# Seven block products in place of eight in the gate-and-up part of a two-layer encoder step

### Which function is being tuned?

```python
def swiglu(h, w_gate, w_up, w_down):
    return (jax.nn.silu(h @ w_gate) * (h @ w_up)) @ w_down
```

### What does the change do?

Steps 0 and 1 stay as they are. In the other twenty the product of the two weight tiles with the activations is taken as a product of 2 by 2 blocks with seven block products (Winograd's form) in place of eight. The weights are cut into a11, a12 (gate, first and second half of the 1,024 features) and a21, a22 (up). The tokens are cut into two groups of 576, and each group into two quarters of 288 tokens; b11, b12 are the first and second quarter of each group for the first 512 features, b21, b22 for the second. The products, in PE's order:

| k | weights | activations | sum it goes to | |
|---|---|---|---|---|
| 0 | a11 | b11 | y | then copied as "a" |
| 1 | s1 = a21 + a22 | t1 = b12 - b11 | z | then copied as "d" |
| 2 | s2 = s1 - a11 | t2 = b22 - t1 | y | then copied as "b" |
| 3 | a12 | b21 | x | a + x is the first gate half |
| 4 | s3 = a11 - a21 | t3 = t2 - b11 | y | d + y is the second up half |
| 5 | s4 = a12 - s2 | b22 | z | b + z is the second gate half |
| 6 | a22 | t4 = b21 - t2 | y | y is the first up half |

One product is 2 groups x 4 feature tiles x 3 = 24 matmuls of 288 columns. The activation sums t1 to t4 are formed once for each stage, by operations of 576 columns (4 on ACT and 16 on DVE for the sums, then 16 high parts on ACT and 8 low parts each on DVE and POOL), and lie where `c.y` was; the weight sums are formed on POOL in `w_raw` for every step. Each of the seven weight blocks (128 by 512) is split by ACT and DVE. The weights come in four transfers of 256 KB in place of two of 512 KB. A low half on POOL, a gate half, a middle half now have 576 columns.

```diff
+FORMS = ("a11", "s1", "s2", "a12", "s3", "s4", "a22")
+    def load(self, sp, u, names):          # u > 0
+            elif name == "a11":
+                sp.wait_ge(self.formed, 4 * (u - 1) + 3)
+            elif name == "a21":
+                sp.wait_ge(self.lo_split, N_FORMS * (u - 1) + 5)
+            elif name == "a12":
+                sp.wait_ge(self.formed, 4 * (u - 1) + 4)
+            else:
+                sp.wait_ge(self.lo_split, N_FORMS * (u - 1) + 7)
...
+    def products(self, pe, u, par, first=False):
+        for k, name in enumerate(FORMS):
+            pe.wait_ge(self.hi_ready, N_FORMS * u + k + 1)
+            pe.wait_ge(self.lo_split, N_FORMS * u + k + 1)
+            if k == 1:
+                if first:
+                    pe.wait_ge(self.mid_made, self.n_mid - 2)
+                else:
+                    pe.wait_ge(self.sum_read, 3 * u)
+            if k == 2:
+                pe.wait_ge(self.copied, 3 * u + 1)
+            if k == 4:
+                pe.wait_ge(self.copied, 3 * u + 3)
+            if k == 6:
+                pe.wait_ge(self.sum_read, 3 * u + 2)
+            for g in range(2):
+                for j in range(KD // 2):
+                    c.nc.tensor.matmul(out[:, g, 0:QW], wh, xh, start=begins, stop=False, ...)
+                    c.nc.tensor.matmul(out[:, g, 0:QW], wh, xl, start=False, stop=False, ...)
+                    mm = c.nc.tensor.matmul(out[:, g, 0:QW], wl, xh, start=False, stop=ends, ...)
...
+    def form(self, pool, u, n):
+            at_least(pool, self.lo_split, N_FORMS * (u - 1) + 6)
+            ins = g.tensor_tensor(raw("s1"), raw("a21"), raw("a22"), ALU.add)
+            pool.wait_ge(self.lo_split, N_FORMS * u + 2)
+            ins = g.tensor_tensor(raw("s2"), raw("s1"), raw("a11"), ALU.subtract)
+            ins = g.tensor_tensor(raw("s3"), raw("a11"), raw("a21"), ALU.subtract)
+            pool.wait_ge(self.lo_split, N_FORMS * u + 4)
+            ins = g.tensor_tensor(raw("s4"), raw("a12"), raw("s2"), ALU.subtract)
...
+    def scalar(self, act, mid_hi):         # ACT, one step
+            self.split_hi(act, u, 5)
+            if not first: self.silu(act, u - 1, 1 - par, 1)
+            self.copy(act, u, par, "a")
+            self.split_hi(act, u, 6)
+            if not first: self.high(act, mid_hi, u - 1, 1 - par, 0)
+            self.copy(act, u, par, "d")
+            self.split_hi(act, u + 1, 0)
+            if not first: self.high(act, mid_hi, u - 1, 1 - par, 1)
+            self.copy(act, u, par, "b")
+            self.split_hi(act, u + 1, 1)
+            self.split_hi(act, u + 1, 2)
+            self.silu(act, u, par, 0)
+            self.split_hi(act, u + 1, 3)
+            self.split_hi(act, u + 1, 4)
...
+    def vector(self, dve):                 # DVE, one step
+            if not first: self.middle_first(dve, u - 1, 1 - par)
+            self.split_lo(dve, u, 5)
+            if not first: self.middle_second(dve, u - 1, 1 - par)
+            self.split_lo(dve, u, 6)
+            self.split_lo(dve, u + 1, 0)
+            self.split_lo(dve, u + 1, 1)
+            self.gate_first(dve, u, par)       # + x, then * factor
+            self.split_lo(dve, u + 1, 2)
+            self.up_second(dve, u, par)
+            self.split_lo(dve, u + 1, 3)
+            self.gate_second(dve, u, par)      # + z, then * factor
+            self.split_lo(dve, u + 1, 4)
...
+    def gpsimd(self, pool, mid_hi, mid_lo):    # POOL, one step
+            self.form(pool, u, 4)
+            if not first: gate(u - 1, 1 - par, 1); low(u - 1, 1 - par, 0)
+            self.form(pool, u + 1, 1)
+            if not first: low(u - 1, 1 - par, 1)
+            self.form(pool, u + 1, 2)
+            gate(u, par, 0)
+            self.form(pool, u + 1, 3)
...
@@ stage_gate_up, DVE @@
+            split_next(dve, c.split_lo, 1)
+            seven.t_form(dve, range(0, 2))
+            if early:
+                combine(0, 0)
+            lead.factor(dve, 2)
+            scale(0, 2)
+            for b in range(1 if early else 0, BLOCKS):
+                combine(0, b)
+            seven.t_form(dve, range(2, 4))
+            seven.t_split_lo(dve, 0)
+            seven.vector_first(dve)            # split_lo of a11, s1, s2
+            scale(1, 0)
+            seven.t_split_lo(dve, 2)
+            scale(1, 1)
+            scale(1, 2)
+            seven.vector_second(dve)           # split_lo of a12, s3
+            for b in range(BLOCKS):
+                combine(1, b)
+            seven.vector(dve)
```

More of the change, by code:

```diff
@@ L1829, in _, with at_least @@
             lead.gpsimd(pool)
-def stage_gate_up(c, block, tag, s, mid_hi, mid_lo, post, pre, x_in, x_out, early, out=None):
+QW, HALF = T // 4, KD // 2 * P
+FORMS = ("a11", "s1", "s2", "a12", "s3", "s4", "a22")
+BLOCKS_OF = dict(a11="b11", s1="t1", s2="t2", a12="b21", s3="t3", s4="b22", a22="t4")
+SUMS_OF = dict(a11="y", s1="z", s2="y", a12="x", s3="y", s4="z", a22="y")
+N_FORMS = len(FORMS)
+def at_least(engine, semaphore, value):
+    if not isinstance(value, int) or value > 0:
+        engine.wait_ge(semaphore, value)
@@ L1837, in stage_gate_up @@
+def stage_gate_up(c, block, tag, s, mid_hi, mid_lo, post, pre, x_in, x_out, early, w, out=None):
     nc = c.nc
+    LEADING = 2
+    units, end = FT - LEADING, s + 2 * FT
     with ExitStack() as ctx:
-        gate = c.sbuf(tag + "_gate", [P, 3, BW], F32, ctx)
-        mid = c.sbuf(tag + "_mid", [P, 3, BW], F32, ctx)
-        bank = [c.psum(f"{tag}{b}", [P, 512], ctx) for b in range(8)]
+        pairs = [c.psum(f"{tag}{b}", [P, 2, 512], ctx) for b in range(4)]
+        bank = [pairs[b // 2][:, b % 2, :] for b in range(8)]
@@ L1871, in _ @@
             lead.sync(sp)
-            load_ring(c, sp, s, s + 2 * FT)
+            seven.sync(sp)
+            for j in range(2):
+                seven.raw_free(sp, j)
+                src = c.segment_of(end)[0][0][j, :, :]
+                row = (end + j) % 2
+                sp.dma_start(c.w_raw[:, row, 0:DOWN_K * P], src).then_inc(c.w_loaded[row], 16)
+            seven.counts_of_loads(sp)
+            for j in range(2, 4):
+                c.load_weights(sp, end + j)
         @block.tensor
@@ L1876, in product @@
             def product(i, j, b, hook=None):
-                if isinstance(i, int):
-                    hook = hook or lead.sums_late(pe, i, j, b)
-                if not (isinstance(i, int) and i == 0):
+                hook = hook or lead.sums_late(pe, i, j, b)
+                if i:
                     pe.wait_ge((scaled, mid_ready)[j], b - 2 + 3 * i)
@@ L1886, in first_step @@
                 product(0, j, b, hook)
-            def body(i, leading, last):
-                if leading and i == 0:
-                    lead.tensor(pe, first_step)
-                elif leading:
-                    for b in range(BLOCKS):
-                        for j in range(2):
-                            c.weights_split(pe, s + j, i)
-                            product(i, j, b)
-                else:
+            lead.tensor(pe, first_step)
+            for i in range(1, LEADING):
+                for b in range(BLOCKS):
@@ new lines, in high @@
+                nc.scalar.copy(mid_hi[:, i, blk(b)], mid[:, b, :]).then_inc(hi_ready, 1)
+            split_next(act, c.split_hi, 0)
+            seven.t_begin(act)
+            lead.root(act, 1 if early else 2)
+            split_next(act, c.split_hi, 1)
+            for b in range(BLOCKS):
+                if early and b == 2:
+                    high(0, 0)
+                    lead.root(act, 2)
+                silu(0, b)
+            for b in range(1 if early else 0, BLOCKS):
+                high(0, b)
@@ new lines, in _ @@
+            act.wait_ge(c.x_stored, 16 * c.x_stores)
+            seven.t_split_hi(act, 0)
+            seven.scalar_first(act)
+            seven.t_split_hi(act, 1)
+            seven.t_split_hi(act, 2)
+            for b in range(BLOCKS):
+                silu(1, b)
+            seven.split_hi(act, 0, 3)
+            seven.split_hi(act, 0, 4)
+            seven.t_split_hi(act, 3)
+            for b in range(BLOCKS):
+                high(1, b)
+            seven.scalar(act, mid_hi)
+            seven.counts_of_splits(act, seven.hi_ready, c.w_hi_ready)
@@ L1980, in _ @@
+            c.split_hi(act, end, 0, seven.product, N_FORMS * (units - 1) + 5)
+            seven.scalar_end(act, mid_hi)
+            c.split_hi(act, end + 1, 0, seven.product, N_FORMS * units)
         @block.gpsimd
@@ L1982, in _, with gated @@
             lead.gpsimd(pool)
-            def body(i):
+            def gated(i):
                 for b in range(BLOCKS):
```

439 lines of the change are left out of this document (351 added, 88 removed).

### Where does the old version spend its time?

The page is one execution under the profiler, slowest core; times in us unless marked ns, Lnnn a source line. Parts: engine busy times, 40 slices in busy tenths (PEclk is TensorE's granted clock), DMA queues, the critical chain, the costliest instruction groups (busy, mean ns, idle before and its releaser), DMA issues. The chain is left out here.

```text
span 3087.5 us, 46161 instructions
## 1 busy us (share of the span) xinstructions
PE 2965.9 (96%) x17674; PEld 1767.9 (57%) x17674; DVE 1396.1 (45%) x2154; ACT 915.0 (30%) x1727; POOL 800.2 (26%) x775
## 2 busy tenths in 40 slices
PE   7899999999999999799999999999879999999997
PEld 4565565666666666455565565555445666666664
DVE  6465337222222111879659659559572222221113
ACT  4232235222222111345325325325342222221111
POOL 2021104222222000537317307317233222221001
PEclk9999999999999999899999999999989999999998
DMA  3100223111111111310220220220141111111113
GB/s 124 53 28 22 29 72 133 41 48 42 47 48 49 47 47 46 133 62 25 68 65 23 70 69 18 76 63 16 66 143 44 44 48 41 48 45 52 47 56 114
DMA packets 78964, 178.28 MB, mean 58 GB/s; under 512 B 15216, under 2 KB 43504, under 8 KB 78704
## 3 DMA queue, kind: packets, MB, share of 16 engines
q1 hardware_dynamic: 78832, 176.50, 18.0%
HBM read 147.53 MB, written 28.94 MB: 57 GB/s over the span
## 5 line engine op out<-in xcount | busy, mean ns | idle before, releaser
L149 PE MATMUL f_gu<-x_hi,w_hi 128*128 128x384 f16 x2112 | 691.9, 328 | 12.0 <-DVE x_lo L635 9.4
L150 PE MATMUL f_gu<-x_lo,w_hi 128*128 128x384 f16 x2112 | 692.3, 328 | 0.0
L151 PE MATMUL f_gu<-x_hi,w_lo 128*128 128x384 f16 x2112 | 692.0, 328 | 0.0
L133 DVE SCALAR_TENSOR_TENSOR w_lo<-w_raw,w_hi 128x1024 f16<-128x1024 f32 (+1 forms) x151 | 201.0, 1331 | 373.5 <-ACT w_hi L122 373.5
L151 PE MATMUL f_dn<-f_mid_hi,w_lo 128*128 128x384 f16 x1056 | 344.2, 326 | 0.0
L150 PE MATMUL f_dn<-f_mid_lo,w_hi 128*128 128x384 f16 x1056 | 344.2, 326 | 0.0
L149 PE MATMUL f_dn<-f_mid_hi,w_hi 128*128 128x384 f16 x1056 | 344.2, 326 | 0.0
L149 PEld LDWEIGHTS f_gu<-x_hi,w_hi 128*128 128x128 f16 x2112 | 207.4, 98 | 155.8 <-DVE x_lo L635 9.8
L150 PEld LDWEIGHTS f_gu<-x_lo,w_hi 128*128 128x128 f16 x2112 | 207.4, 98 | 140.7 <-issue 7.3
L151 PEld LDWEIGHTS f_gu<-x_hi,w_lo 128*128 128x128 f16 x2112 | 207.6, 98 | 138.4 <-issue 2.9
L122 ACT ACTIVATE w_hi<-w_raw 128x1024 f16<-128x1024 f32 (+1 forms) x151 | 167.9, 1113 | 219.3 <-PE f_dn L151 194.1
(11 more groups left out here) (373 smaller groups left out, 5520.7 us busy)
## 6 DMA issues: line engine op xcount, KB each, us to landing
w_raw<-in_gate_up SPq DMA_DIRECT2D x88, 512.0 KB, 3.5
w_raw<-in_ssm_w SPq DMA_DIRECT2D x56, 512.0 KB, 3.6
w_raw<-in_down SPq DMA_DIRECT2D x32, 704.0 KB, 4.1
...
w_raw<-in_ab_w_in SPq DMA_DIRECT2D x18, 512.0 KB, 3.6
ss_state<-in_state SPq DMA_DIRECT2D x32, 256.0 KB, 3.8
out_new_state<-ss_state SPq DMA_DIRECT2D x32, 256.0 KB, 2.3
...
```

What stands on the lines that cost most here:

```text
L133: self.nc.vector.scalar_tensor_tensor(self.w_lo[:, u % 2, 0:cols], self.w_raw[:, u % 2, 0:cols], WSCALE, self.w_hi[:, u % 2, 0:cols], ALU. ...
L149: self.nc.tensor.matmul(out, wh, xh, start=(first and k == 0), stop=False)
L150: self.nc.tensor.matmul(out, wh, xl, start=False, stop=False)
L151: mm = self.nc.tensor.matmul(out, wl, xh, start=False, stop=(last and k == k_tiles - 1))
```

### How fast was the old version?

| | |
|---|---|
| time, 3 runs | 3,097.11 us median (3,095.83 to 3,098.27) |
| the profiled execution | span 3,087.5 us from its first to its last instruction; its time outside the span is not shown apart, and the median lies 9.6 us above the span |
| mean granted TensorE clock | 0.978 |
| PE / DVE / ACT / POOL busy | 2,965.9 (96%) / 1,396.1 (45%) / 915.0 (30%) / 800.2 (26%) us |
| weight loads (PEld) | 1,767.9 us, 17,674 of them |
| DMA | 178.28 MB, mean 58 GB/s |
| gate-and-up matmuls | 2,112 on each of L149, L150, L151 |

### Did it help?

The edit saved 1.8% of the run time.

The changed kernel took **3,039.4 us** (median of 4 runs, 3,037.7 to 3,040.1) where the kernel before took 3,096.5 beside it: a ratio of **0.9815** [0.9801, 0.9828], 1.85% faster. The forecast was 3,030 us, in a range of 3,012 to 3,070. The medians lie 57.1 us apart, the spans of the two profiled executions 50.5 us (3,087.5 and 3,037.0); the forecast had 66.8 us.

The account below looks back on a forecast made before the run. It took the gate-and-up part to be bound by the columns PE streams. Span 3,087.5 - 112.8 saved + 42.6 stage-start waits + 3.4 clock = 3,020.7, plus 9.6 to the median: 3,030 us, range 3,012 to 3,070.

Parts of the forecast that it names:

- the pitch: PE's spacing of matmuls in the steady gate-and-up steps: 0.1225 us at 288 columns, against 0.1625 at 384.
- the 112.8 us: PE time saved in the seven-product steps: 2.82 us in each of 40, from 23.40 to 20.58 us a step.
- the second term: Start of both gate-and-up stages: PE waits for the first products' inputs, 42.6 us plus 3.4 of lower clock.
- two long waits: PE in unit 0 waits for `combine` before product 1 and ACT's copy before product 2; 24.9 and 17.7 us lost per stage.
- The cover of 2.1 us: Steady step: `up_second` ends at 15.5 us, PE needs it for product 6 at 17.6, so PE does not wait.
- the held turn in each step: Rival, chance 0.20: a POOL operation holds the lock before late DVE operations, 1.06 us in some 38 steps, +40: 3,070.
- strict turns: Rival, chance 0.05: DVE and POOL never overlap in the steady step, 24.7 us a step, +165: 3,195.
- the loads not hidden: Rival, chance 0.02: a quarter of each weight load stands beside its matmul, pitch 0.1475, step 24.8 us, +169: 3,199.
- The cheaper start: Rival, chance 0.08: PE's waits at the stage starts are half of those added up, 23 for 46: 3,007.
- the chain: Stage start: serial DVE, ACT and POOL work from the third `combine` of step 0 to copy a, 37.0 us.
- The restart: After a long wait at the stage start, PE runs some 3.4 us at 1.2 GHz and loses 1.7 us.
- the 9.6 between this execution's span and the median of the runs: Whole kernel: 9.6 us added to the forecast span of 3,020.7 to reach the median, 3,030 us.

Follow-up runs that it names:

- experiment 7: Changed kernel with the weight sum s1 formed three times over in each unit, two more POOL operations at the head of a step's longest chain: 3,052.5 us.
- experiment 10: No edit: the kernel before and the changed kernel each profiled a second time; measured 3,090.0 and 3,040.8 us.
- experiments 4: Changed kernel with four ordinary steps ahead instead of two, parts of t made beside steps 1 and 2, copy a first in unit 0: 3,009.4 us.
- experiment 6: Changed kernel with four ordinary steps ahead, copy a first, all of `t_form` behind step 0's third `combine`, its second half behind step 1: 2,994.6 us.

### Why was the prediction right, and what was off?

**Right.** The bound (PE's columns), the pitch and the 112.8 us; that steady steps cost nothing; the start as the second term, with its two long waits and what ends them, at 52.3 us for the 46.0 forecast. The cover of 2.1 us in a steady step fits experiment 7 (2.2 hidden) and is not shown by it. Of the rivals, the held turn in each step is out (PE at 300.00 of 300), strict turns too, and with a pitch of 0.1224 the loads not hidden, so the Trainium skill's rule on the spacing of pairs (TensorE: Matmul & The Clock Gate, "Back-to-back issue gap") does not hold here at 288 columns. The estimate by it carried the section's 25 ns over from 128 columns; for 512 the same section gives about 131 ns, less than the 0.2161 us of the earlier trace rows, so it did not bear a price at 288 either way. The cheaper start did not come either.

**The sum against the traces**, by stretches, in us of span:
- f0 (526.9 us before, 500.4 after): forecast -56.4 + 24.9 + 1.7 = -29.8, measured -26.5: 3.3 too good. Copy a ended 1.95 later behind the third `combine` than worked out: 0.8 in `t_form` (8.1 for 7.3), then DVE's low parts of t3, 3.1 more than alone, of which POOL's queue took up a part. And the clock stayed low behind the last wait from 565.32 to 570.7, 5.4 us, where I took 3.4 from the earlier trace rows: 2.8 us lost, not 1.7 (from the end of copy a to the start of product 5 it was 11.66 us, for 8.82 of three products).
- f1 (541.2 and 507.2): forecast -37.0, measured -34.0: the chain again, 1.97, and a `combine` 0.6 later. The restart cost 1.9, nearly as forecast.
- Between them, where nothing was changed: forecast 0, measured +9.3 (10.9 in the stretch of experiment 10, -1.6 around it).
- Ahead of f0 and behind f1 +0.7. Sum: 16.3 us, 3,020.7 forecast for a span of 3,037.0.
- Two sums of the forecast are off without weight: its two pitches leave 0.0017 us fixed, not 0.0025 (0.1223 at 288 columns), and POOL's 10.6 us at 1.31 are 13.9, not 13.2 (strict turns 25.4 us a step, not 24.7).

**The step that failed** is the last one, "with the 9.6 between this execution's span and the median of the runs": only 2.1 us of it lie around the span (3,090.02 and a span of 3,087.9 in experiment 10; 1.7 in the changed kernel). The other 7.5 are what its profiled execution was faster than the median. I carried it over to the changed kernel as if it were fixed; there the time around the span is 1.7. This made up for nearly half of the 16.3 us, so that the median missed by only 9.1. That is luck: over half of the 16.3 us lies in a stretch that the forecast had at nothing, and neither error was foreseen. Whether the two have one cause, a fast execution of the kernel before in its profile, the traces can't say.

**Where 52 of the 112.8 us went back**: off the steady part, into the start of two stages. That it was cover, and not work or contention alone, is shown by experiments 4 and 6: with two more ordinary steps of 23.4 us to lie beside, the same operations left no wait before any of the seven products, and in experiment 6 the start of a stage cost 1.4 us in place of some 26.
